# Experts stage of a decoder layer: two places for the turned rows, the turn at the end of VectorE's round, and the third tile's down weights copied by ScalarE

### What is the reference?

```python
D_MODEL, N_GROUPS, EXP_PER_GROUP, EXPERT_TOP_K, D_EXPERT = 1024, 4, 8, 2, 256   # 2048 + 32 tokens
def expert_block(args):
    xblk, e = args
    h = jax.nn.silu(xblk @ w_gate[e]) * (xblk @ w_up[e])
    return h @ w_down[e]
...
y = yb[dest] * sg[:, None].astype(yb.dtype)
return jax.ops.segment_sum(y, st, num_segments=n_tok)
```

### What does the change do?

`xT` gets a second place, in memory that the routing left behind, and each place is two halves. VectorE turns the rows of round s+2 at the end of its round s, in two instructions of half the size, and waits for the up products of round s instead of those of round s+1. It keeps the hidden rows of round s before that, behind its down copy, where it kept them at the start of round s+1. ScalarE copies the down weights of tiles 2 and 3, VectorE those of tile 1 alone; ScalarE's store of the results is issued before these copies instead of behind them.

```diff
-        xT = ph.sb("xT", [P, KD, P])
+        xT_own = ph.sb("xT", [P, KD, P])
+        xT_rest = [m.rearrange("p (k t) -> p k t", k=KD // 2) for m in (logits[:].rearrange("p t n -> p (t n)")[:, 0:512],
+                                                                       pk.oh[:].rearrange("p a t e -> p (a t e)")[:, 0:1024].bitcast(F32))]
+        xT = [[xT_own[:, 0:4], xT_own[:, 4:8]], xT_rest]
...
-                    pool.wait_ge(x_kept, j)
+                    pool.wait_ge(x_kept, 2 * j - 2)
...
-                    pe.wait_ge(x_kept, j + 2)
+                    pe.wait_ge(x_kept, 2 * j + 2)
...
-                def copy_down(e):
-                    x = CT - 1
+                def copy_down(e, earlier):
...
-                    nc.scalar.copy(d_of[x].rearrange("p k d -> p (k d)"), w.d[:, bass.ds(e % WD, 1)].rearrange("p a k d -> p (a k d)")).then_inc(d_kept[x], 1)
+                    for x, ex in ((CT - 2, earlier), (CT - 1, e)):
+                        nc.scalar.copy(d_of[x].rearrange("p k d -> p (k d)"), w.d[:, bass.ds(ex % WD, 1)].rearrange("p a k d -> p (a k d)")).then_inc(d_kept[x], 1)
...
                     keep_y(i, 1 - b, s - 1)
-                    copy_down(e)
                     store(1 - b, s - 1)
+                    copy_down(e, earlier)
...
-                    for x in range(1, CT - 1):
+                    for x in range(1, CT - 2):
                         nc.vector.tensor_copy(d_of[x].rearrange("p k d -> p (k d)"), w.d[:, bass.ds(e[x] % WD, 1)].rearrange("p a k d -> p (a k d)")).then_inc(d_kept[x], 1)
...
-                    dve.wait_ge(gu_full, CT * j + CT)
+                    if j is None:
+                        dve.wait_ge(x_kept, 2)
+                    else:
+                        dve.wait_ge(gu_full, CT * j)
                     dve.wait_ge(w.x_loaded[slot], landed)
-                    nc.vector.transpose(xT[:].rearrange("p k (x s) -> p k x s", x=CT),
-                                        xg[:, slot, :].rearrange("p (x f k) -> p k x f", x=CT, k=KD)).then_inc(x_kept, 1)
+                    rows = xg[:, slot, :].rearrange("p (x f k) -> p k x f", x=CT, k=KD)
+                    for h in range(2):
+                        nc.vector.transpose(xT[slot][h].rearrange("p k (x s) -> p k x s", x=CT), rows[:, 4 * h:4 * h + 4]).then_inc(x_kept, 1)
...
                     for k in range(2):
-                        keep_hidden(s - 1, k)
-                    if more:
-                        turn(1 - b, landed, s + 1)
-                    for k in range(2):
                         gated(b, s, k)
                     if more:
                         copy_gate_up(s + 1, after)
 
                     dve.wait_ge(y_full, 2 * CT * s + 2 * CT)
                     copy_down(s, e)
+                    for k in range(2):
+                        keep_hidden(s, k)
+                    if landed is not None:
+                        turn(b, landed, s + 2)
```

More of the change, by code:

```diff
@@ L3283, in _, with experts @@
                                         ALU.mult, ALU.add).then_inc(quarters_known, 1)
-def experts(nc, c, slot_quarter, tables, place, last, w):
+def experts(nc, c, slot_quarter, tables, place, last, w, logits, pk):
     expert_of, groups_before = tables
@@ L3347, in _ @@
                         load_residual(sp, c, last, t)
-                sp.wait_ge(x_kept, NBLK + 1)
+                sp.wait_ge(x_kept, 2 * NBLK)
                 sp.dma_start(w.rows[:, 0, :], c.inp["ln2_g"].to_broadcast([P, D])).then_inc(w.affine_loaded, 16)
@@ L3398, in up @@
                             weights = gu_of[x][:, :, k, :] if x else w.gu[:, bass.ds(e % WS, 1), :, k, :].rearrange("p a g f -> p (a g) f")
-                            m = nc.tensor.matmul(pG[slot][tile_of(x), :].rearrange("p (g f) -> p g f", g=2), xT[:, k, tile_of(x)], weights,
+                            m = nc.tensor.matmul(pG[slot][tile_of(x), :].rearrange("p (g f) -> p g f", g=2), xT[slot][k // 4][:, k % 4, tile_of(x)], weights,
                                                  start=(k == 0), stop=(k == KD - 1))
@@ L3462, in keep_first, with last_of @@
                         act.wait_ge(x_turned, h + 1)
-                        nc.scalar.copy(xT[:, 4 * h:4 * h + 4, :], pX[h][:].rearrange("p (k t) -> p k t", k=4)).then_inc(x_kept, 1)
-                def last_of(j):
-                    return act.value_load(expert_of[0:1, bass.ds(CT * j + CT - 1, 1)], min_val=0, max_val=NE - 1)
+                        nc.scalar.copy(xT[0][h], pX[h][:].rearrange("p (k t) -> p k t", k=4)).then_inc(x_kept, 1)
+                def last_of(j, x=CT - 1):
+                    return act.value_load(expert_of[0:1, bass.ds(CT * j + x, 1)], min_val=0, max_val=NE - 1)
                 def copy_gate_up(e):
@@ L3499, in step @@
                 def step(s, b, i, more=True):
-                    e = last_of(s)
+                    e, earlier = last_of(s), last_of(s, CT - 2)
                     if more:
@@ L3506, in step @@
                     keep_y(i, 1 - b, s - 1)
-                    copy_down(e)
                     store(1 - b, s - 1)
+                    copy_down(e, earlier)
                 nc.scalar.activation(sg[:, 0:1], c.ident[:, 0:1], ACT.Silu)
-                e, after = last_of(0), last_of(1)
+                e, earlier, after = last_of(0), last_of(0, CT - 2), last_of(1)
                 keep_first()
@@ L3583, in step @@
                     copy_down(s, e)
+                    for k in range(2):
+                        keep_hidden(s, k)
+                    if landed is not None:
+                        turn(b, landed, s + 2)
                 e, after = middle_of(0), middle_of(1)
                 copy_gate_up(0, e)
-                turn(1, 16 * CT, 1)
+                turn(1, 16 * CT, None)
                 for k in range(2):
@@ L3591, in _ @@
                 copy_down(0, e)
+                for k in range(2):
+                    keep_hidden(0, k)
+                turn(0, 16 + 16 * CT, 2)
                 with dve.Fori(0, rounds) as i:
-                    step(2 * i + 1, 1, 16 * CT * i + (16 + 16 * CT))
-                    step(2 * i + 2, 0, 16 * CT * i + 2 * 16 * CT)
+                    step(2 * i + 1, 1, 16 * CT * i + 2 * 16 * CT)
+                    step(2 * i + 2, 0, 16 * CT * i + (16 + 2 * 16 * CT))
                 for s in range(2 * rounds + 1, NBLK):
-                    step(s, s % 2, 16 * CT * ((s + 1) // 2) + (16 if s % 2 else 16 * CT), s + 1 < NBLK)
-                for k in range(2):
-                    keep_hidden(NBLK - 1, k)
+                    step(s, s % 2, 16 * CT * ((s + 2) // 2) + (16 * CT if s % 2 else 16) if s + 2 < NBLK else None, s + 1 < NBLK)
 ZS = 3
@@ L3801, in build @@
                 if upto >= 9:
-                    experts(nc, c, slot_quarter, tables, place, last, w)
+                    experts(nc, c, slot_quarter, tables, place, last, w, logits, pk)
                 if upto >= 10:
```

### What does the profiler show before the change?

The page is one execution under the profiler, slowest core; times in us unless marked ns, Lnnn a source line. Parts: engine busy times, 40 slices in busy tenths (PEclk is TensorE's granted clock), DMA queues, the critical chain, the costliest instruction groups (busy, mean ns, idle before and its releaser), DMA issues. The chain is left out here.

```text
span 2854.9 us, 46824 instructions
## 1 busy us (share of the span) xinstructions
PE 2636.4 (92%) x16258; PEld 1727.2 (60%) x16260; DVE 1996.8 (70%) x3025; ACT 1545.2 (54%) x2600; POOL 842.5 (30%) x1046
## 2 busy tenths in 40 slices
PE   8999999999999899988887887999999599999987
PEld 7766888978999645555455665555555443344433
DVE  5977933867994487678776736664453688889868
ACT  2134887933777457866867756411010155556546
POOL 3422433323333101211413313112230133353345
PEclk9999999999999999999999999999999699999999
DMA  3312433222443422310200138744551488887967
GB/s 119 117 46 74 143 103 104 69 65 70 141 140 120 142 78 70 93 31 20 64 12 9 47 108 281 249 161 148 182 187 55 158 327 311 313 297 292 351 244 284
DMA packets 241678, 415.59 MB, mean 146 GB/s; under 512 B 31236, under 2 KB 156940, under 8 KB 232538
## 3 DMA queue, kind: packets, MB, share of 16 engines
q1 hardware_dynamic: 176978, 252.38, 26.7%
q0 software_dynamic: 26112, 85.89, 8.8%
q10 hardware_dynamic: 38416, 75.08, 7.1%
HBM read 319.93 MB, written 97.44 MB: 146 GB/s over the span
## 5 line engine op out<-in xcount | busy, mean ns | idle before, releaser
L553 PE MATMUL p_ps_acc<-p_x_hi,p_w_hi 128*128 128x352 f32 (+2 forms) x1480 | 528.6, 357 | 2.0 <-DVE p_x_lo L859 2.0
L553 PE MATMUL p_ps_acc<-p_x_lo,p_w_hi 128*128 128x352 f32 (+2 forms) x1480 | 518.2, 350 | 0.0
L553 PE MATMUL p_ps_acc<-p_x_hi,p_w_lo 128*128 128x352 f32 (+2 forms) x1480 | 518.1, 350 | 0.0
L900 DVE SCALAR_TENSOR_TENSOR g_shared<-g_late,p_taps,g_shared 128x1024 f32<-128x1024 f32 x360 | 435.1, 1236 | 8.5
L553 PEld LDWEIGHTS p_ps_acc<-p_x_hi,p_w_hi 128*128 128x128 f32 (+1 forms) x1480 | 275.9, 186 | 62.6 <-issue 25.9
L3399 PE MATMUL e_ps_G<-l_wgu,e_xT 128*32 x656 | 292.8, 600 | 1.9 <-ACT e_xT L3463 1.5
L3399 PE MATMUL e_ps_G<-g_shared,e_xT 128*32 128x512 f32 x656 | 292.6, 599 | 0.0
L3399 PE MATMUL e_ps_G<-g_late,e_xT 128*32 128x512 f32 x1312 | 292.4, 599 | 0.0
L553 PEld LDWEIGHTS p_ps_acc<-p_x_lo,p_w_hi 128*128 128x128 f32 (+1 forms) x1480 | 276.2, 187 | 26.6 <-issue 0.5
L553 PEld LDWEIGHTS p_ps_acc<-p_x_hi,p_w_lo 128*128 128x128 f32 (+1 forms) x1480 | 275.7, 186 | 27.0
L476 POOL CAST p_w_hi<-g_late 128x1024 fp32r<-128x1024 f32 x74 | 97.5, 1317 | 603.2 <-PE p_ps_acc L553 584.3
(11 more groups left out here) (632 smaller groups left out, 5568.2 us busy)
## 6 DMA issues: line engine op xcount, KB each, us to landing
g_late<-in_w_in_dram SPq DMA_DIRECT2D x72, 512.0 KB, 4.1
l_wgu<-in_w_gate_dram SPq DMA_DIRECT2D x32, 1024.0 KB
l_wgu<-in_w_up_dram SPq DMA_DIRECT2D x32, 1024.0 KB
l_wd<-in_w_down_dram SPq DMA_DIRECT2D x30, 1024.0 KB, 14.4
yb<-e_y ACTq DMA_DIRECT2D x41, 512.0 KB
featT<-p_stage ACTq DMA_DIRECT2D x28, 528.0 KB
featT<-p_stage ACTq DMA_DIRECT2D x28, 512.0 KB
g_late<-featT SPq DMA_DIRECT2D x54, 256.0 KB, 5.4
```

What stands on the lines that cost most here:

```text
L553: m = nc.tensor.matmul(acc[slot][tb][0:rows, 0:width], wp[:, slot, k, 0:rows], xp[:, k, at], start=(k == 0 and i == 0), stop=(k == KD - 1 ...
L900: ch.mark(nc.vector.scalar_tensor_tensor(dst, src, wt, dst, ALU.mult, ALU.add))
```

### How fast was the old version?

| What | Value |
|---|---|
| Span of the profiled execution | 2854.9 us |
| Its own time | 2856.69 us |
| Up products, first to last start | 2278.1 to 2760.3 us |
| PE busy, 2300 to 2400 us | 99.63 of 100 us |
| DVE busy, 2300 to 2400 us | 91.43 of 100 us |
| ACT busy, 2300 to 2400 us | 61.03 of 100 us |
| PE busy, 2400 to 2500 us | 88.26 of 100 us |
| DMA share, 2300 to 2400 and 2400 to 2500 us | 0.82 and 0.83 |

### What happened to the run time?

The edit hardly moved the run time (+0.40%).

The kernel after took 2866.88 us (median of 16 runs, 2858.27 to 2875.9), the kernel before 2856.41 us (16 runs beside them). The ratio is 1.0040, 95% interval 1.0026 to 1.0054: slower by 7 to 15 us.

A forecast was written before the change was run, and what follows sets the result against it. TensorE's own work, about 10.9 us a round, was taken as the floor. Gains of 9 and 3 us, less about a third and about 1 us for the last round, left about 7.5 us: 2848 us, range 2842 to 2856.

The forecast's parts named there:

- The step that failed: On ScalarE: it gains a copy of 1.90 us and can carry it, idling 4.0 us in each of 37 waits for TensorE.
- The part on the loop through VectorE: In clean rounds: TensorE no longer waits 0.22 us each for VectorE's turn and copies, about 9 us in all.
- The term for late loads: Behind four late loads of down weights: down products begin about 0.8 us sooner each, 3 us in all.
- its whole 12 us: Over the expert rounds: the clean gain of about 9 us and 3 us behind late loads, before deductions.
- The 0.8 us: Behind each late load: two ScalarE copies take 3.8 us, where the down products began some 4.6 us after the copy's start.
- the share given back: At late weights: faster rounds reach them sooner and wait longer, taking back about a third of 12 us.
- The last round's 1 us: In the last expert round: two ScalarE copies stand in line, costing about 1 us more.
- The rival: Behind late loads: two ScalarE copies delay down products 1.9 us in some eight rounds, clean gain swallowed; 2867 us, chance 0.08 slower.

### Why was the prediction wrong?

The forecast was 2848 us (2842 to 2856), faster by about 8 us; the kernel took 2866.9 us, 1.0040 times the time before (1.0026 to 1.0054).

**The main cause is one line of the change that the forecast did not price.** The change also issues ScalarE's store of the results ahead of its down copies instead of behind them. With that line alone put back the changed kernel took 2848.5 us, 0.9959 times the time before (0.9943 to 0.9975); with that line alone put into the kernel before, it took 2870.2 us, 1.0039 times (1.0022 to 1.0056). So the line costs 0.4% by itself and 0.8% together with the rest of the change.

**The step that failed: the forecast set ScalarE's 4.0 us of idle time a round against one more copy of 1.9 us, and the moved store at nothing.** The copy did fit. The sum left out what the store does when it stands in front. The store waits for ScalarE's own copy of the results to end, so the queue can no longer run ahead of the engine: 0.17 us until the store, 0.35 us to issue it, and 0.9 us of semaphore and register work for the down copies, 1.41 us of idle engine in the trace, in 36 of the 41 rounds. In the kernel before, that work was done by the queue while the engine was copying. With it, from an activation to the end of the down copies ScalarE takes 10.66 us (2334.94 to 2345.60), the down products start 0.58 us later, and from there to the activation after next TensorE needs 11.24 us: this pair of rounds took 22.48 us, 11.24 each, where the clean rounds, those without a late load of weights, were 11.20 on average. Without the 1.41 us the loop would be 21.07 us, shorter than two of the 10.81 us rounds (21.62) that TensorE takes when ScalarE does not hold it up, so it stops counting: the clean rounds with the store put back are 10.81 us.

**The part on the loop through VectorE was right, its size a little low.** The forecast said that the second place for turned rows takes a wait of 0.22 us a round from TensorE and leaves a floor of about 10.9 us. With the store put back the clean round went from 11.10 to 10.81 us, 0.29 us in each of 31, and the first round from 11.80 to 9.38, which the forecast had not seen. The second place with VectorE's new order alone, with the copy left on VectorE and the store behind, took 2846.7 us, 0.9958 times the time before (0.9942 to 0.9975): all of the gain that the runs can resolve comes from there. Moving the copy to ScalarE adds nothing to it that the timed runs show. In the two traces, one of each, it makes the late rounds longer (119.8 instead of 115.8 us for four pairs): the down products begin 4.24 instead of 3.07 us behind each landing, 4.7 us in sum.

**The term for late loads had the wrong sign.** Four times down weights land late, and ScalarE and TensorE wait for them. The forecast said that the down products would begin 0.8 us sooner behind each landing, 3 us in all, and gave back about a third of its whole 12 us, since quicker rounds reach the weights sooner. The four pairs of rounds took 122.6 us instead of 116.8. The 0.8 us are the difference of 4.6 us, read from one round, and two copies of 1.9 us. In the kernel before they began 3.9, 4.8, 4.8 and 3.9 us behind it, and after the change 4.2 to 4.3 us each time: 0.3 us less in sum, not 3. From there to the end of the pairs it took 0.8 us more (53.8 us in sum instead of 53.0). TensorE was busy throughout in both kernels, but behind its wait its matmuls took 1.06 us at first instead of 0.60, at a granted clock of 0.50, its level of 1.2 GHz; the mean over these stretches was 0.80 to 0.87 before and 0.81 to 0.85 after.

The rest, 5.3 us, is longer waiting for the weights. With the store put back it is 3.9 us, and 2.4 us with the second copy back on VectorE too, so the share given back was about right. For two of the four loads the traces put the difference on the store: they landed 13.93 and 13.62 us after the activation, and 11.88 and 11.59 us with the store put back (11.59 and 11.45 before), though issued at the same point. In the first of these stretches the queue with the store's 0.52 MB took 9.2% of the DMA engines' 13.93 us, which is 1.28 us, and the queue with the loads 10.1 us instead of 9.4 for the same 3.8 MB: together the 2.0 us. The Trainium skill, "DMA: Bandwidth & Descriptors", section "Issuing engines are not separate DMA queues", says that DMAs started by ScalarE, SyncE or GpSimd run on the same 16 DMA engines and interleave. This trace agrees: both queues moved data in that stretch, in which the engines were busy for 0.94 of the time. For the other two loads the traces do not show it: with the store put back they waited 14.65 and 12.22 us, longer than with it (13.71 and 10.49), probably because quicker rounds came to them sooner.

**The last round's 1 us was not seen apart.** The forecast added it because two ScalarE copies stand in line there. From the last activation to the end it took 93.9 us before and 95.2 after, but 93.1 with the store put back, where the two copies stand in line as well.

**The rival had the right time by another way.** The forecast's slower case gave 2867 us by 1.9 us behind each late load in eight rounds, with the clean gain swallowed by the loads. The time came out by luck: two copies behind a late load cost 1.2 us more than one in each of four rounds (4.24 instead of 3.07 us), not 1.9 in eight. Between the kernel with the line and the one without it 12.2 of 15.1 us lie in the clean rounds (347.3 us in sum against 335.1), and the gain there was lost on ScalarE's queue, not to the loads.

### What carries over to other kernels?

Count an engine's queue, not only its engine: here a DMA issue that waited for the engine's own last result drained the queue, and what stood behind it did its register and semaphore work in the open, 1.41 us a round with the issue. Put such a store behind the next piece of work, not in front of it, and look at what reports to other engines stand behind it too. When a change has several parts, price each line of the diff, the one that seems to cost nothing as well; here that line outweighed the rest.

### What did the runs show of the hardware that was not expected?

An engine with 4.0 us to spare per round could still lengthen the rounds. In the kernel before with only the store moved ahead, ScalarE waited 105.0 us for TensorE over the stage, and yet the clean rounds grew from 11.10 to 11.42 us. By the timelines the reason is a semaphore that its queue sends: it came 2.7 us later, and VectorE's queue had register loads behind it. Four such loads stand in each of VectorE's rounds there, 305 ns each (median of 162):

```profile
L3535 DVEq TENSOR_LOAD <-l_expert_of x162: 297/305/1139, 2273.1 to 2767.7; - x162
```

The Trainium skill, "DMA: Bandwidth & Descriptors", section "Latency and other measured facts", puts the floor of a `tensor_load` at about 600 ns; the trace has half of that for its TENSOR_LOAD, and the measurement decides. The whole chain from the report to the kept hidden rows took 4.2 us, so the loads are only a part of it; what fills the rest was not measured singly.
